# One step of a hybrid mLSTM and sparse-attention layer: sample steps, gate spread, last norm and head norm rearranged

## The chip, the cores and the metric

The kernel runs on one core of a Trainium2 chip. The metric is the device time of one execution in microseconds (us). The engines are TensorE (PE: matmuls; its weight loads are PEld), VectorE (DVE), ScalarE (ACT), GpSimd (POOL) and SyncE (SP), which issues most DMAs. Each runs its own list of instructions in order and waits on semaphores.

## What is computed

One inference step of a one-layer decoder trunk: 512 prompt tokens and 8 sample sequences of 4 tokens (together 544 columns), model width 1024, in float32.

```python
z = x @ w_in + b_in
qk = silu(causal_dwconv(m_qk, mconv_prev))
h, c, n, m = mlstm_chunkwise(q, k, v, ig, log_sigmoid(f))
mix_m = sigmoid(m_o) * head_norm(h, mlstm_norm_w)
o_c, o_s, o_w = nsa_attend(...)
mix = concat(mix_m, g0*o_c + g1*o_s + g2*o_w)
x1 = layer_norm(ALPHA*x + mix @ w_out, ln1)
u = causal_dwconv(x1 @ w_up + b_up, fconv_prev)
y = layer_norm(ALPHA*x1 + (gelu(u_a)*u_b) @ w_down, ln2)
```

`head_norm` subtracts the mean over the 64 entries of a head and divides by the root of the variance. The mLSTM runs in chunks with exponential gates; attention has a compressed, a selected and a window branch. The prompt attends to itself; each sample sequence attends to 2048 past tokens that lie in a paged cache, 16 pages each, found by a page table.

## The kernel before, in words

Activations lie with the feature on partitions and the token on columns. Each large product is made of three products of values that were split into a high part (ACT, `high`, L495) and a low remainder (DVE, `low`, L498). `split_lo(n)` makes the low part of the weight tile n.

**The w_in stage.** 27 tiles of 128 output columns (`ZT`), 48 matmuls each over 8 k-steps (L1881 and L1883 are the two column halves). The sample's attention is cut into small steps, `decode_half(g, i, h)`: g counts pairs of sequences, i the pages' turn, h halves of a turn. `halves_of_tiles` (L188) hands these steps out: `HALVES[n]` lists, for tile n, pairs of a k-step and a step; PE runs the step ahead of that k-step of the tile. Tiles 5 to 20 have five each, at k = 0, 2, 3, 5, 7; the tail (tiles 21 to 26) four each, at 0, 2, 4, 6. PE's part of a step transposes a page (L1925, L1933), compresses it (L1945), and multiplies scores (L1956, L1964) and values (L1995, L1999, L2033). DVE's part is `past_scores` (L1268 to L1278), `window_probs` (L1263), `select` (the top 16 blocks; L1299 to L1315) and `selected_probs` (L1322); ACT has copies and the exponentials (L873).

DVE's loop over n (L1366) runs all steps of `HALVES[n]`, then `split_lo(n+2)`, and then what tile n leaves: `rows_out(n)`, or for the eight tiles that feed the causal convolution `rows_conv` (L1148), which waits until PE has finished tile n and ACT has copied it. So what PE needs early in tile n+1 stands behind `rows_conv(n)`. ACT's loop is: high part of tile n+2, the steps of tile n+1 around the sigmoid or copy of tile n.

POOL issues half of the cache pages as DMAs (L553: two pages' 192 KB pieces, L581: the 64 KB pieces) in the order of the page turns, SP the other half and the weights.

**The pair loop.** 32 pairs of a query block and a head pair (`PAIRS`, m = 0 to 34 with a lag of 2; query block i = m // 8, key width 128(i+1)). For each m PE multiplies scores (L2220) into PSUM, DVE makes the logits (L1428, L1432), ACT the exponential (L978), DVE divides and gates (`gated`, L1438 to L1441), PE transposes the probabilities (L2230), ACT copies them (L987), and PE multiplies the values (L2204). `mixed(i)` (L1446) copies a finished query block. Between the pairs runs the prompt's mLSTM in four chunks c of 128 tokens, one of `exponents, states, scores, values` at each m. `exponents(c)` (L2251) spreads gates over the heads: `gl` (40 rows) times `rows`, 512 columns into each of two banks (L2260). POOL fills `rows` with masks of ones and gate maxima (`masked_rows`, L724). DVE then centres the heads (`centred_heads`) and sums their variance (`head_variance`) within the loop.

Behind the loop: ACT takes the root of the variance (L1009), DVE the reciprocal (L1549) and one multiply over all four chunks (L1550), PE transposes the heads (L2329), and DVE applies the norm weight and the output gate (L1555). Then comes the sample's mLSTM, a chain of small instructions from L1561 on. The output projection starts with the attention half of `mixt`; the mLSTM half gets its high (ACT) and low (DVE, `mixed_low`, L1613) parts when the sample's mLSTM is done (`sd_end`).

**The last norm.** `inverse` (L1738) takes the reciprocal deviation per token and makes diagonal matrices of it on DVE; PE's `spread` (L2412) multiplies them by ones, so that every partition has the row; DVE multiplies all 8 tiles by it (two instructions each, L1862 and L1863, from PSUM); ACT applies weight and bias (L1127), and SP stores.

## Time and profile before

| | us |
|---|---|
| median of 3 runs | 925.68 |
| lowest and highest run | 924.83 and 926.03 |
| the profiled execution's own time | 931.38 |
| its span on the core | 929.4 |

The profile was taken from one execution, so its rows add up to its span of 929.4 us, with 2.0 us around it; the median of the runs is what is predicted. In a timeline a row gives the start (us from the span's start), the time until the end of the last of the merged instructions, the engine, the line, the operation, what it writes and reads, the shapes, the count, and in brackets the idle time of the engine before it with what ended that. PEclk in a window is the clock that TensorE was granted, as a share of its full 2.4 GHz; 0.50 is its lower level. An engine that is idle costs nothing unless another waits for it.

### The profile page before, as it was taken

Reading aid. Unit: us, or ns where it says so; the run is one execution under the profiler, and the core shown is the slowest. Engines: PE = TensorE matmul, PEld = TensorE weight load, DVE = VectorE, ACT = ScalarE, POOL = GpSimd, SP = SyncE. Lnnn points to the kernel's source line nnn. Section 1 sums busy time; section 2 is a strip of 40 time slices with the busy share of each in tenths; the row PEclk is TensorE's granted clock in tenths of the full one; section 3 lists DMA queues with packets and bytes.
Section 4 is the critical chain, followed back from the end, with each engine's and each line's share of the span. In section 5 each row is a group of like instructions: output and inputs, shape, how many; then the busy total and the mean of one; then the engine's idle time right before and its main releaser. Section 6 shows DMA issues by size and latency. Waiting matters only on the chain.

```text
span 929.4 us, 20070 instructions
## 1 busy us (share of the span) xinstructions
PE 865.3 (93%) x7843; PEld 784.5 (84%) x7843; DVE 594.2 (64%) x1227; ACT 406.0 (44%) x769; POOL 134.6 (14%) x248
## 2 busy tenths in 40 slices
PE   6999989898988899897889999999999999999994
PEld 6998878777877666665769999999999999999993
DVE  4622336541433687877887678888888888755556
ACT  4332345543523233477233355655555556222213
POOL 2022213253432200000010011111111111000000
PEclk9999989899989577999689999999999999999997
DMA  9267686677566000000214245222222222223212
GB/s 325 71 214 241 228 282 216 211 229 229 154 213 227 2 1 1 1 1 8 98 47 130 89 159 181 92 92 81 80 92 91 92 85 73 91 80 94 87 58 96
DMA packets 54888, 112.46 MB, mean 121 GB/s; under 512 B 7089, under 2 KB 32466, under 8 KB 54282
## 3 DMA queue, kind: packets, MB, share of 16 engines
q1 hardware_dynamic: 47074, 90.54, 29.7%
q0 software_dynamic: 6528, 17.83, 6.2%
q10 hardware_dynamic: 1192, 2.81, 0.8%
q8 instruction: 62, 1.02, 0.4%
q14 instruction: 32, 0.26, 0.1%
HBM read 105.54 MB, written 12.40 MB: 127 GB/s over the span
## 4 chain that ended last, share of the span: by engine, by line
PE 80%; DVE 10%; issue 4%; DMA 2%; ACT 2%; POOLq 2%; POOL 0%; ACTq 0%; SPq 0%; DVEq 0%
PE q L1883 32%; PE q L1881 29%; PE q L2204 2%; PE q L2220 2%; PE q L2230 2%; PE q L1945 1%; POOLq L517 1%; DVE xt L1428 1%; PE q L1933 1%; DMA arena<-in_pool 1%; PE q L2294 1%; DVE xt L1441 1%; PE q L1999 1%; PE q L1956 1%; PE q L2194 1%
## 5 line engine op out<-in xcount | busy, mean ns | idle before, releaser
L498 DVE TENSOR_TENSOR wring_r<-wring,whi_r 128x1024 fp32r<-128x1024 f32 (+1 forms) x101 | 120.2, 1191 | 162.3 <-ACT whi_r L495 162.0
L1881 PE MATMUL q<-arena_r,whi_r 128*128 128x256 f32 x712 | 212.4, 298 | 11.9 <-DVE wring_r L498 8.9
L1883 PE MATMUL q<-arena_r,whi_r 128*128 128x288 f32 (+1 forms) x712 | 214.1, 301 | 0.0
L1883 PE MATMUL q<-arena_r,wring_r 128*128 128x288 f32 (+1 forms) x712 | 213.7, 300 | 0.0
L1881 PE MATMUL q<-arena_r,wring_r 128*128 128x256 f32 x712 | 202.8, 285 | 0.0
L495 ACT ACTIVATE whi_r<-wring 128x1024 fp32r<-128x1024 f32 (+1 forms) x101 | 104.4, 1035 | 212.9 <-PE q L1883 212.5
L1883 PE MATMUL q<-xt_r,whi_r 128*128 128x290 f32 (+1 forms) x552 | 166.1, 301 | 0.0
L1881 PEld LDWEIGHTS q<-arena_r,whi_r 128*128 128x128 f32 x712 | 137.4, 193 | 23.4 <-DVE wring_r L498 8.9
L1881 PE MATMUL q<-xt_r,whi_r 128*128 128x256 f32 x552 | 157.0, 284 | 0.0
L1881 PEld LDWEIGHTS q<-arena_r,wring_r 128*128 128x128 f32 x712 | 137.5, 193 | 0.0
L1883 PEld LDWEIGHTS q<-arena_r,whi_r 128*128 128x128 f32 x712 | 137.5, 193 | 0.1
L1883 PEld LDWEIGHTS q<-arena_r,wring_r 128*128 128x128 f32 x712 | 137.2, 193 | 0.0
L1881 PEld LDWEIGHTS q<-xt_r,whi_r 128*128 128x128 f32 x552 | 106.4, 193 | 0.0
L1883 PEld LDWEIGHTS q<-xt_r,whi_r 128*128 128x128 f32 x552 | 106.1, 192 | 0.0
L987 ACT ACTIVATE whi<-q 128x128 f32<-128x128 f32 (+3 forms) x64 | 24.9, 436 | 67.3 <-PE q L2230 67.2
L553 POOL DMA_DIRECT2D arena<-in_pool x64 | 34.7, 542 | 132.3 <-PE q L1945 66.1
L826 ACT ACTIVATE mixt<-q 128x512 f32<-128x512 f32 x40 | 23.9, 598 | 68.0 <-PE q L1933 56.9
L1883 PE MATMUL q<-zt_r,whi_r 128*128 128x288 f32 x176 | 51.9, 297 | 0.0
L1881 PE MATMUL q<-zt_r,whi_r 128*128 128x256 f32 x176 | 49.0, 280 | 0.0
L763 POOL COPY smem<-zt 128x2 f32<-128x2 f32 x42 | 8.8, 211 | 247.1 <-ACT zt L1097 247.1
L581 POOL DMA_DIRECT2D arena<-in_pool x64 | 34.4, 537 | 53.8 <-issue 25.1
L1096 ACT ACTIVATE zt<-cst,sm 128x512 f32<-128x512 f32 x42 | 30.5, 727 | 26.5 <-DVE cst L1800 26.5
(458 smaller groups left out, 1564.0 us busy)
## 6 DMA issues: line engine op xcount, KB each, us to landing
wring<-in_w_up SPq DMA_DIRECT2D x42, 512.0 KB, 3.4
wring<-in_w_in SPq DMA_DIRECT2D x27, 512.0 KB, 5.0
arena<-in_pool SPq DMA_DIRECT2D x64, 192.0 KB, 3.5
arena<-in_pool POOLq DMA_DIRECT2D x64, 192.0 KB, 4.3
wring<-in_w_down SPq DMA_DIRECT2D x24, 448.0 KB, 3.2
arena<-in_pool SPq DMA_DIRECT2D x64, 64.0 KB, 2.2
arena<-in_pool POOLq DMA_DIRECT2D x64, 64.0 KB, 2.6
wring<-in_w_out SPq DMA_DIRECT2D x8, 512.0 KB, 7.1
```

Of the source, the lines that this page charges most:

```text
L495: return eng.activation(out, src, ACT.Copy)
L498: return eng.tensor_tensor(out, src, hi.bitcast(F32), ALU.subtract)
L553: eng.dma_start(pages[:, o % PAGE_RING, :], rows[k][:, 0:384]).then_inc(pg_land[o % PAGE_RING], 16)
L581: eng.dma_start(home[:, s, :], rows[s][:, 384:512]).then_inc(land, 16)
L826: act.activation(skt[i % SG], t, ACT.Copy).then_inc(nd_te, 1)
L987: act.activation(ptb[:, m % 2, g, 0:w], bank[4 + g][:, 0:w], ACT.Copy).then_inc(np_te, 1)
L1096: act.activation(u[:, 2:514], t[:, 0:T], ACT.Identity, bias=b, scale=-1.0)
L1881: pe.matmul(out[:, 0, 0:HALF], w, x[:, 0:HALF], start=(kk == 0 and n == 0), stop=(end and n == 2))
L1883: mm = pe.matmul(out[:, 1, 0:width - HALF], w, x[:, HALF:width], start=(kk == 0 and n == 0), stop=(end and n == 2))
L2204: return pe.matmul(bank[6][p, 128 * j:128 * j + 128], v, probs, start=start, stop=stop, skip_group_check=True)
L2220: mm = pe.matmul(bank[g][:, 0:w], q_of(GQ * g + j, i), zt[64 * g:64 * g + 64, (Z_SK, Z_WK)[k], 0:w], start=True, stop=True)
L2230: mm = pe.transpose(bank[4 + g][:, 128 * kk:128 * kk + 128], pb[:, m % 3, g, 128 * kk:128 * kk + 128], ident)
```

## The change

It has four parts.

A. The tail's steps get other k-steps and tiles (`places`), and DVE's loop over n now runs the steps of tile n+1, those with k up to 2 ahead of `split_lo(n+2)` and of tile n's rows, the others behind them.

B. `gl` and `rows` get a copy in partitions 64 to 103, so the two products of L2260 read different row halves: rows 0 to 39 for bank 2, rows 64 to 103 for bank 3. POOL writes each half's masks.

C. In the last norm ACT makes the diagonals and copies the spread row from PSUM to SBUF; DVE multiplies each tile by it in one instruction.

D. The prompt mLSTM's head norm and gating move into the pair loop: ACT's root at m = 20, DVE's reciprocal and the four chunks' multiply at m = 22 to 25, PE's transposes at m = 26 to 29 (into banks 2 and 3), DVE's gating and ACT's high parts at m = 27 to 30, DVE's low parts before the last `mixed`. Behind the sample's mLSTM only the 32 sample columns are split, in one instruction each.

```diff
@@ -193,8 +193,10 @@
     for n, x in enumerate(body):
         t = len(body) // (TAIL - FIRST)
         out[FIRST + n // t].append(((0, 2, 3, 5, 7)[n % t], x))
-    for n, x in enumerate(tail):
-        out[TAIL + n // 4].append(((0, 2, 4, 6)[n % 4], x))
+    places = [(0, 1, 3, 5, 7), (0, 2, 4, 7), (4, 6), (0, 1, 3, 5, 7), (0, 2, 4, 6), (0, 2, 4)]
+    order = iter(tail)
+    for n, at in enumerate(places):
+        out[TAIL + n] = [(k, next(order)) for k in at]
     return out
@@ -234,7 +236,7 @@
         gfx = sb("gfx", [64, NT])
         gf = gfx[0:8, :]
         dsc = sb("dsc", [128, 1256])
-        gl = sb("gl", [40, NT])
+        gl = sb("gl", [104, NT])
         gi = gl[0:8, :]
         ga = sb("ga", [8, NT])
         gmx = sb("gmx", [40, T])
@@ -294,7 +296,7 @@
         comb = smem[:, 3072:3592].rearrange("p (q t e) -> p q t e", q=2, t=4)
         sq = smem[:, 3592:4104].rearrange("p (h d) -> p h d", h=H)
         carried = zt[:, Z_G, 0:520].rearrange("p (s t e) -> p s t e", s=2, t=4)
-        rows = mixt[0:40, 0:4, :].rearrange("p k c -> p (k c)")[:, 0:2048].rearrange("p (s c) -> p s c", s=2)
+        rows = mixt[0:104, 0:4, :].rearrange("p k c -> p (k c)")[:, 0:1024].rearrange("p (s c) -> p s c", s=2)
         hc = zt[:, Z_MV:Z_MV + 4, :].rearrange("p k c -> p (k c)")[:, 0:2048].rearrange("p (j h d) -> p j h d", j=4, h=H)
         wv = zt[:, Z_SV:Z_CV + 1, :].rearrange("p k c -> p (k c)")[:, 0:2080].rearrange("p (i h c) -> p i h c", i=4, h=H)
@@ -701,7 +703,8 @@
             pool.memset(ga[:, 0:T], 1.0).then_inc(prep, 1)
             pool.memset(gl[:, :], 0.0).then_inc(gl_set, 1)
             pool.wait_ge(gl_set, 1)
-            pool.memset(gl[32:40, :], 1.0).then_inc(gl_set, 1)
+            pool.memset(gl[32:40, :], 1.0)
+            pool.memset(gl[96:104, :], 1.0).then_inc(gl_set, 1)
             pool.wait_ge(gl_set, 2)
             pool.memset(qb, 0.0).then_inc(nd_z, 1)
             issued = [0]
@@ -717,17 +720,22 @@
             pool.memset(rows, 0.0).then_inc(gl_set, 1)
             pool.wait_ge(gl_set, 3)
             for s in range(2):
-                pool.tensor_copy(by_block(rows[0:8, s]).rearrange("p (q t) c -> p q t c", q=2),
-                                 bc(by_head(ident[0:8, 0:8]), 128)).then_inc(ml_rc, 1)
-            pool.wait_ge(ml_rc, 2)
+                for q in range(2):
+                    pool.tensor_copy(by_block(rows[64 * q:64 * q + 8, s]),
+                                     bc(by_head(ident[0:8, 0:8])[:, q], 128)).then_inc(ml_rc, 1)
+            pool.wait_ge(g_rdy, 1)
+            pool.tensor_copy(gl[64:72, 0:T], gi[:, 0:T]).then_inc(ml_rc, 1)
+            pool.wait_ge(ml_rc, 5)
             def masked_rows(c):
                 if c >= 2:
                     pool.wait_ge(ml_d, c - 1)
                     pool.wait_ge(ml_wv, c + 1)
-                pool.tensor_tensor(by_block(rows[32:40, c % 2]).rearrange("p (q t) c -> p q t c", q=2),
-                                   gm_neg[:, 128 * c:128 * c + 128].unsqueeze(1).unsqueeze(1).broadcast_to([8, 2, 4, 128]),
-                                   bc(by_head(ident[32:40, 32:40]), 128), ALU.mult).then_inc(ml_r, 1)
+                for q in range(2):
+                    last = pool.tensor_tensor(by_block(rows[64 * q + 32:64 * q + 40, c % 2]),
+                                              gm_neg[:, 128 * c:128 * c + 128].unsqueeze(1).broadcast_to([8, 4, 128]),
+                                              bc(by_head(ident[32:40, 32:40])[:, q], 128), ALU.mult)
+                last.then_inc(ml_r, 1)
                 pool.wait_ge(ml_r, c + 1)
             for c in range(2):
@@ -1005,8 +1013,12 @@
                     cmp_exp(i)
                 if m >= 8 and c == 0:
                     cmp_probs_t(i - 1)
-            act.wait_ge(ml_n, QT)
-            act.activation(var[:, :], var[:, :], ACT.Sqrt, bias=epsc[:, :], scale=1.0 / HD).then_inc(ml_sd, 1)
+                if m == 4 * QT + 4:
+                    act.wait_ge(ml_n, QT)
+                    act.activation(var[:, :], var[:, :], ACT.Sqrt, bias=epsc[:, :], scale=1.0 / HD).then_inc(ml_sd, 1)
+                if 0 <= m - 27 < 4:
+                    act.wait_ge(ml_mx, m - 26)
+                    high(act, mix_hi[0][:, m - 27, 0:T], mixt[:, m - 27, 0:T]).then_inc(m_hi, 1)
             act.wait_ge(np_mx, QT)
@@ -1025,8 +1037,7 @@
             act.wait_ge(sd_end, 1)
-            for k in range(4):
-                high(act, mix_hi[0][:, k, :], mixt[:, k, :]).then_inc(m_hi, 1)
+            high(act, mix_hi[0][:, :, T:NT], mixt[:, 0:4, T:NT]).then_inc(m_hi, 1)
             def shifted(n):
                 act.wait_ge(ln_pe, pe_stat(n, "first"))
@@ -1122,6 +1133,14 @@
             act.activation(mean[:, T:NT], q4[2][:, 1, HALF:HALF + NS], ACT.Copy).then_inc(ln_act, 1)
             act.activation(s4[:, 0:1], epsc[:, :], ACT.Sqrt)
             root(1)
+            act.wait_ge(ln_dve, 4)
+            dg = scaled[0]
+            for c in range(QT):
+                act.activation(dg[:, 128 * c:128 * c + 128], ident, ACT.Copy, scale=tok5[:, c:c + 1])
+            act.activation(dg[:, T:NT], ident[:, 128 - NS:128], ACT.Copy, scale=tok5[:, 4:5]).then_inc(ln_act, 1)
+            act.wait_ge(ln_pe, pe_stat(1, "spread"))
+            act.activation(rstd[:, 0:T], bank[6], ACT.Copy)
+            act.activation(rstd[:, T:NT], bank[7][:, 0:NS], ACT.Copy).then_inc(ln_act, 1)
             for m in range(KD):
                 act.wait_ge(ln_u, m + 1)
                 act.activation(xt[:, m, :], xt[:, m, :], ACT.Identity, bias=vec("ln2_b", m),
@@ -1364,7 +1383,9 @@
                     to_mix(p - 1)
             for n in range(ZT):
-                for _, half in HALVES[n]:
+                steps = HALVES[n + 1] if n + 1 < ZT else []
+                soon = [half for at, half in steps if at <= 2]
+                for half in soon:
                     decode_half(*half)
                 if n == 4:
                     rows_out(n)
@@ -1385,6 +1406,8 @@
                     table_rows()
                 if n == 3:
                     gate_columns()
+                for _, half in steps[len(soon):]:
+                    decode_half(*half)
             def token_columns(i):
                 dve.wait_ge(tok_t, 3 * i + 1)
@@ -1543,18 +1566,22 @@
                     centred_heads((m - 6) // 4)
                 if 6 <= m < 4 * QT + 6 and m % 4 == 3:
                     head_variance((m - 7) // 4)
+                c = m - 22
+                if c == 0:
+                    dve.wait_ge(ml_sd, 1)
+                    link(dve.reciprocal(var[:, :], var[:, :]))
+                if 0 <= c < QT:
+                    dve.tensor_tensor(hc[:, c, :, :], hc[:, c, :, :], bc(var[:, 8 * c:8 * c + 8], HD),
+                                      ALU.mult).then_inc(ml_hn, 1)
+                t = m - 27
+                if 0 <= t < 4:
+                    dve.wait_ge(ml_t, t + 1)
+                    dve.scalar_tensor_tensor(out=mixt[:, t, 0:T], in0=bank[2 + t % 2], scalar=vec("norm_w", t),
+                                             in1=zt[:, Z_MO + t, 0:T], op0=ALU.mult, op1=ALU.mult).then_inc(ml_mx, 1)
+            for n in range(4):
+                dve.wait_ge(m_hi, n + 1)
+                low(dve, mixt_lo[:, n, 0:T], mixt[:, n, 0:T], mix_hi[0][:, n, 0:T])
             mixed(QT - 1)
-            dve.wait_ge(ml_sd, 1)
-            link(dve.reciprocal(var[:, :], var[:, :]))
-            dve.tensor_tensor(hc[:, :, :, :].rearrange("p j h d -> p (j h) d"),
-                              hc[:, :, :, :].rearrange("p j h d -> p (j h) d"), bc(var[:, :], HD),
-                              ALU.mult).then_inc(ml_hn, 1)
-            for t in range(4):
-                dve.wait_ge(ml_t, t + 1)
-                dve.scalar_tensor_tensor(out=mixt[:, t, 0:T], in0=bank[t % 2], scalar=vec("norm_w", t),
-                                         in1=zt[:, Z_MO + t, 0:T], op0=ALU.mult, op1=ALU.mult).then_inc(ml_mx, 1)
             s = lambda c: s32[:, 8 * c:8 * c + 8]
             dve.wait_ge(sd_qz, 1)
@@ -1611,9 +1638,8 @@
             dve.tensor_tensor(DN, DN, QN, ALU.add).then_inc(sd_dve, 1)
             def mixed_low(n):
-                dve.wait_ge(m_hi, n + 1)
-                h, k = (1, n) if n < 4 else (0, n - 4)
-                low(dve, mixt_lo[:, 4 * h + k, :], mixt[:, 4 * h + k, :], mix_hi[h][:, k, :]).then_inc(m_lo, 1)
+                dve.wait_ge(m_hi, 4 + n + 1)
+                low(dve, mixt_lo[:, 4 + n, :], mixt[:, 4 + n, :], mix_hi[1][:, n, :]).then_inc(m_lo, 1)
             for n in range(4):
                 mixed_low(n)
@@ -1657,8 +1683,8 @@
             last.then_inc(sd_end, 1)
-            for n in range(4, KD):
-                mixed_low(n)
+            dve.wait_ge(m_hi, KD + 1)
+            low(dve, mixt_lo[:, 0:4, T:NT], mixt[:, 0:4, T:NT], mix_hi[0][:, :, T:NT]).then_inc(m_lo, 4)
             for h in range(4):
                 expand(h)
             dve.wait_ge(sd_in, 48)
@@ -1738,6 +1764,9 @@
             def inverse(n):
                 dve.wait_ge(ln_act, act_stat(n, "root"))
+                if n == 1:
+                    dve.reciprocal(tok5[:, :], tok5[:, :]).then_inc(ln_dve, 1)
+                    return
                 link(dve.reciprocal(tok5[:, :], tok5[:, :]))
                 dg = scaled[0]
                 dve.tensor_tensor(by_block(dg[:, 0:T]), ident.unsqueeze(1).broadcast_to([128, 4, 128]),
@@ -1857,10 +1886,9 @@
             for m in range(3, KD):
                 last = centred(m)
             link(last)
-            dve.wait_ge(ln_pe, pe_stat(1, "spread"))
+            dve.wait_ge(ln_act, 8)
             for m in range(KD):
-                dve.tensor_tensor(xt[:, m, 0:T], xt[:, m, 0:T], bank[6], ALU.mult)
-                dve.tensor_tensor(xt[:, m, T:NT], xt[:, m, T:NT], bank[7][:, 0:NS], ALU.mult).then_inc(ln_u, 1)
+                dve.tensor_tensor(xt[:, m, :], xt[:, m, :], rstd, ALU.mult).then_inc(ln_u, 1)
         @block.tensor
         def _(pe):
@@ -2257,8 +2285,8 @@
                     pe.wait_ge(tok_v_ev, QT + 1)
                     pe.wait_ge(tok_k_ev, 2 * QT + 2)
                 for q in range(2):
-                    mm = pe.matmul(bank[2 + q], gl[:, token_rows(c)], rows[:, c % 2, 512 * q:512 * q + 512],
-                                   start=True, stop=True)
+                    p = slice(64 * q, 64 * q + 40)
+                    mm = pe.matmul(bank[2 + q], gl[p, token_rows(c)], rows[p, c % 2, :], start=True, stop=True)
                 mm.then_inc(ml_d, 1)
             def states(c):
@@ -2295,6 +2323,15 @@
                                        tv[:, c, 2 * t + q, :], start=True, stop=True)
                 mm.then_inc(ml_v, 1)
+            def turned_heads(t):
+                pe.wait_ge(ml_hn, QT)
+                if t >= 2:
+                    pe.wait_ge(ml_mx, t - 1)
+                for j in range(QT):
+                    mm = pe.transpose(bank[2 + t % 2][:, 128 * j:128 * j + 128],
+                                      hc[:, j, 2 * t:2 * t + 2, :].rearrange("p h d -> p (h d)"), ident)
+                mm.then_inc(ml_t, 1)
             mlstm = (exponents, states, scores, values)
             for m in range(PAIRS + LAG + 1):
                 i, c = m // 8, m % 8
@@ -2309,6 +2346,8 @@
                     cmp_keys_and_values()
                 if 2 <= m < 4 * QT + 2:
                     mlstm[(m - 2) % 4]((m - 2) // 4)
+                if 26 <= m < 30:
+                    turned_heads(m - 26)
                 if m >= 8 and c == 2:
                     cmp_values(i - 1)
                 if m >= LAG + 1:
@@ -2321,16 +2360,6 @@
                     cmp_transposed(i)
             pe.wait_ge(np_mx, QT)
-            pe.wait_ge(ml_hn, 1)
-            for t in range(4):
-                if t >= 2:
-                    pe.wait_ge(ml_mx, t - 1)
-                for j in range(QT):
-                    mm = pe.transpose(bank[t % 2][:, 128 * j:128 * j + 128],
-                                      hc[:, j, 2 * t:2 * t + 2, :].rearrange("p h d -> p (h d)"), ident)
-                mm.then_inc(ml_t, 1)
             b7, b5, b4 = bank[7], bank[5], bank[4]
             half = lambda h: slice(64 * (h % 2), 64 * (h % 2) + 64)
             pe.matmul(b7[0:32, 0:8], k32("trib"), gcol[0:32, 80:88], start=True, stop=True).then_inc(sd_pe, 1)
@@ -2410,7 +2439,10 @@
                 token_means(norm_rows[0][2], bank[7]).then_inc(ln_pe, 1)
             def spread(n):
-                pe.wait_ge(ln_dve, 2 * n + 2)
+                if n == 0:
+                    pe.wait_ge(ln_dve, 2)
+                else:
+                    pe.wait_ge(ln_act, 7)
                 pe.matmul(bank[6], ones, scaled[0][:, 0:T], start=True, stop=True)
                 pe.matmul(bank[7][:, 0:NS], ones, scaled[0][:, T:NT], start=True, stop=True).then_inc(ln_pe, 1)
```

## Rows read from the trace of the kernel before

**Rows 1.** The page: busy time and instructions of each engine; the costliest group

```profile
PE 865.3 (93%) x7843; PEld 784.5 (84%) x7843; DVE 594.2 (64%) x1227; ACT 406.0 (44%) x769; POOL 134.6 (14%) x248
...
L498 DVE TENSOR_TENSOR wring_r<-wring,whi_r 128x1024 fp32r<-128x1024 f32 (+1 forms) x101 | 120.2, 1191 | 162.3 <-ACT whi_r L495 162.0
```

**Rows 2.** Waits of PE, 0 to 292 us: total us, times, longest us

```profile
PE q L1964 <- DVE smem L1275: 4.3, 1, 4.3
PE q L2033 <- DVE smem L1322: 4.0, 1, 4.0
PE q L1925 <- DVE smem L1278: 3.4, 1, 3.4
PE q L1933 <- DMA arena<-in_pool: 2.6, 3, 1.5
PE q L1995 <- DVE arena L1266: 2.2, 1, 2.2
```

**Rows 3.** Windows: us, busy (x count) PE, PEld, DVE, ACT, POOL, PEclk, DMA share, GB/s

```profile
128.84:135.66 6.82, 5.40 (x25) 5.40 (x26) 1.37 (x3) 1.42 (x8) 0.55 (x1) 0.50 0.91 373
197.11:200.51 3.40, 3.40 (x34) 3.07 (x36) 0.00 (x0) 0.40 (x1) 2.00 (x4) 0.50 0.64 200
306.34:337.04 30.70, 27.81 (x163) 20.68 (x165) 19.79 (x71) 8.25 (x33) 2.86 (x2) 0.50 0.00 1
399.41:409.41 10.00, 9.59 (x78) 5.38 (x78) 8.96 (x33) 8.07 (x24) 0.00 (x0) 1.00 0.01 2
```

**Rows 4.** Timeline of PE, tile 13

```profile
123.01 1.07 PE L1956 MATMUL q<-mixt,arena 128*32 128x512 f32 x8
```

**Rows 5.** Timeline of DVE, tile 13

```profile
129.39 0.61 DVE L1275 TENSOR_SCALAR smem<-q,arena 128x384 f32<-128x384 f32 x1
```

**Rows 6.** Timeline of DVE, tile 16

```profile
167.62 0.75 DVE L1275 TENSOR_SCALAR smem<-q,arena 128x512 f32<-128x512 f32 x1
```

**Rows 7.** DMA view, 160 to 172 us: KB each, median us to landing

```profile
arena<-in_pool POOLq DMA_DIRECT2D x4, 192.0 KB, 5.8
```

**Rows 8.** Timeline of POOL's queue, 148 to 232 us

```profile
162.08 1.15 POOL L553 DMA_DIRECT2D arena<-in_pool  x2 [1.07 <-issue]
...
182.15 1.14 POOL L553 DMA_DIRECT2D arena<-in_pool  x2 [3.04 <-PE q L1945]
...
188.66 1.15 POOL L553 DMA_DIRECT2D arena<-in_pool  x2 [1.07 <-PE q L1945]
```

**Rows 9.** Timeline of DVE, tile 23

```profile
259.04 1.82 DVE L1322 TENSOR_SCALAR smem<-smem,sm 128x512 f32<-128x512 f32 x5
```

**Rows 10.** Timeline of PE in the pair loop

```profile
302.31 1.88 PE L2260 MATMUL q<-mixt,gl 40*128 40x512 f32 x4
...
402.66 1.13 PE L2220 MATMUL q<-zt 64*128 64x512 f32 x4 [0.40 <-DVE xt L1432]
```

**Rows 11.** Timeline of POOL ahead of the pair loop

```profile
289.62 0.16 POOL L736 MEMSET arena<- 128x32 f32 x1 [5.47 <-PE q L1883]
```

**Rows 12.** Timeline of DVE late in the pair loop

```profile
418.19 0.69 DVE L1428 CUSTOM_DVE_ANT_0 xt<-q,arena 128x512 f32<-128x512 f32 x1 [2.48 <-PE q L2220]
```

**Rows 13.** Timeline of all engines, end of the pair loop to the output projection

```profile
436.32 1.28 ACT L1009 ACT_TABLE_LOAD   x1
...
437.50 0.69 DVE L1446 COPY mixt<-q 128x512 f32<-128x512 f32 x1 [4.39 <-PE q L2204]
...
437.61 0.33 ACT L1009 ACTIVATE var<-var,epsc 128x32 f32<-128x32 f32 x1
...
438.48 2.29 DVE L1550 TENSOR_TENSOR zt<-zt,var 128x2048 f32<-128x2048 f32 x1
...
444.87 0.22 DVE L1561 COPY zt<-zt 128x128 f32<-128x128 f32 x1
...
468.86 0.58 PE L1881 MATMUL q<-arena_r,whi_r 128*128 128x256 f32 x1 [3.06 <-DVE mixt_r L498]
```

**Rows 14.** Timeline of ACT at the end

```profile
920.89 5.98 ACT L1127 ACTIVATE xt<-xt,col 128x544 f32<-128x544 f32 x8 [5.25 <-DVE xt L1863]
```

## The prediction

> **What bounds the kernel now.** I read the page's busy times first, then PE's waits up to 292 us, the granted clock after each wait, the other queues around the waits, and at last the pair loop and its end. TensorE is busy 93% of the span [rows 1], so a change saves time only where PE stands still, where it runs at half clock, or where it has less to do. The projection w_in (27 tiles, 0 to 290 us) carries the sample's attention steps between its k-steps, and PE's waits there are mostly for VectorE (DVE): 4.3, 4.0, 3.4 and 2.2 us for four sample steps [rows 2] (the 8.9 us at the start is not touched). Each of the four waits is followed by a stretch at clock 0.50, the lower level of 1.2 GHz: 6.82 us after each of the three long ones (the first stands for them) and 3.40 us after the short one [rows 3]. Work that is PE's own takes half as long at 2.4 GHz, so a 6.82 us stretch loses another 3.4 us.
>
> **A: sample steps first.** In iteration n DVE now does the early steps (k up to 2) of tile n+1 ahead of split_lo(n+2) and rows_conv(n), and the rest behind them.
>
> First wait, tile 13. PE's scores begin at 123.01 and their transposes follow at 124.0 [rows 4]; past_scores (L1275, L1278) runs only from 129.39 [rows 5], with no idle before it, straight behind rows_conv(12). It was queue order alone. The step now stands ahead of rows_conv: −3.4 for the wait and −3.4 for the clock, **−6.8**.
>
> Second wait, tile 16. past_scores(1,0) runs at 167.62 without idle before it [rows 6]; select(0) and rows_conv(15) stand ahead. Moved up, DVE would be done before PE asks. But the next pages come from GpSimd's (POOL) queue: beat (1,5) is issued at 162.08 [rows 8], and a 192 KB page issued there takes 5.8 us to land [rows 7], to about 167.9. PE would reach it at about 166 (164.1, where it now stops, and some 2 us of products). So of 4.3 about 1.9 returns as a wait for DMA, and I keep the half clock behind it: 4.3 + 3.4 − 1.9 − 3.4 = **−2.4**. Bounds: 0 (PE waits for the page all that time) and −7.7 (the pages come earlier because PE frees their buffers earlier).
>
> Third wait, tile 18, 2.2 us [rows 2] and 1.7 of clock. It goes, but from 182.15 POOL issues without pause, 6.5 us for one beat [rows 8] up to 222, and PE already waits three times, 2.6 us in all, for pages [rows 2]. PE gets to these pages earlier and waits longer. I take **0**, bounds 0 and −3.9.
>
> Fourth wait, tile 23. select(1) on DVE and the exponential on ScalarE (ACT) come first, and the probabilities follow only at 259.04 [rows 9]. The new places put select ahead, into tile 22, and probs into tile 23 with its PE user in tile 24. −4.0 −3.4, and +0.8 since the exponential now stands ahead of ACT's sigmoid and table for the next eviction: **−6.6**. split_lo(n+2), queued behind the moved steps, hides under a tile of about 6 us. Should that cover fail, PE would wait up to its mean of 1.19 us [rows 1] once a tile.
>
> Sum of A: −6.8 − 2.4 + 0 − 6.6 = **−15.8**; bounds −9 and −25.8 (everything goes).
>
> **B: the spread in two row halves.** Two products with 40 rows of contraction become two that stand in different row halves of the array. They take 1.88 us at full clock [rows 10]; the nearest products that already pair row halves are four records of 64x512 in 1.13 us [rows 10], for as many columns. So a pair takes about 1.0, and saves 0.9 at full and 1.8 at half clock. There are four (m = 2, 6, 10, 14), the second and fourth within half-clock stretches such as 306.34 to 337.04 [rows 3]. In the first and third DVE ends the step, so I count 0 there, and −1.6 for each of the others: **−3.2**; bounds 0 and −5.4. POOL makes four masks instead of two and one more copy, but has 5.47 us idle before its next work [rows 11]; without that cover it would cost 2 us once.
>
> **C: last norm.** The diagonal and the copy of the spread go to ACT, DVE multiplies 8 tiles from SBUF in one instruction each. ACT's 8 closing products already set the pace, 5.98 us after an idle of 5.25 [rows 14]; ACT's five small diagonals and two copies take about what DVE's did. **−0.2**, bounds −1 and +0.5.
>
> **D: head norm into the pair loop.** Taken out behind the loop: from DVE's last mix copy at 437.50 to the start of the sample chain at 444.87 lie 7.4 us [rows 13], of which about 1.2 stay (the copy and a POOL memset): −6.2. Later PE's restart at 468.86 waits 3.06 us for four highs and lows over all 544 columns [rows 13]; the change leaves the 32 sample columns there in one piece each, and I take half of it: −1.6. Together −7.8.
>
> Put in: ACT's Sqrt at m = 20 stands between exponentials, so it needs two table loads of 1.28 us [rows 13] and about 0.3, 2.9 in all. DVE gets the reciprocal and four quarters of the 2.29 us multiply [rows 13] at m = 22 to 25, 2.6 in all, and at m = 27 to 30 four passes as the 0.69 us copy at 437.50 [rows 13], 2.8. PE gets four groups of transposes, each under the 1.13 of [rows 10]; ACT four highs in its idle time. Together 8.3 us on ACT or DVE. The loop runs in lockstep there: PE's scores wait for DVE's logits (0.40 at 402.66 [rows 10]), and PE is busy 9.59 of 10.00 us [rows 3]. There is slack only where PE alone ends a step, 2.48 us before 418.19 [rows 12]. DVE's 4.39 us idle before 437.50 [rows 13] takes the four lows but not PE's delay. I walked the steps: the loop ends 5.8 us later, and 1.0 more where a wait of some 2 us for the delayed exponential halves the clock. So +6.8 − 7.8 = **−1.0**. Bounds: −6.4 (both idle times absorb all but 1.4) and +4 (nothing absorbed, and a half-clock stretch: 8.3 + 3.4 − 7.8).
>
> Of the table loads the trace shows 1.28 us with the next instruction 1.29 us after the load's start (436.32 and 437.61 [rows 13]), and so I count no more. The Trainium skill (ScalarE: Activation LUTs, section "What ACT_TABLE_LOAD costs") puts a switch at 2.66 us, since a drain goes with each, and its section on table sets advises against mixing exponentials and roots as this change does; by that the loop would end 2.8 us later and D would be +1.8. The row disagrees on the drain and decides.
>
> **Sum.** −15.8 − 3.2 − 0.2 − 1.0 = −20.2. The profiled execution took 931.38 (span 929.4, 2.0 around it), 5.7 above the median of 925.68; it would become 911.2. On the median: **905.5**.
>
> **Rivals.**
> (1) All of A: the pages come earlier too, since PE frees them earlier. −25.8 instead of −15.8: 895.5. For it: three of the four waits name DVE alone [rows 2]. Against: POOL's unbroken issue [rows 8].
> (2) The pages bind: PE's gain before 222 us is all given back as DMA waits, and only the fourth wait's −6.6 stays. 914.7. For it: PE waits for pages at the end of that stretch even now. Against: in tile 13 the pages were there, for PE waits for DVE alone.
> (3) Slower: D's delay in the loop drops PE to half clock and lockstep keeps it there. PE is nearly always busy there at full clock (9.59 of 10.00 [rows 3], taken for the 34 us from 403 to 437), so they would grow by about 30: 935.5. It decides from two thirds of the stretch at 1.2 GHz (20.2 of 30). For it: one such stretch lasted 30.70 us in this very loop [rows 3]. Against: the clock stays at 1.00 from 399.41 to 409.41 [rows 3], though PE waits 0.40 there [rows 10].
> (4) The change doesn't do what it says: the two halves run one after the other. B is 0: 908.7.
> (5) A switch holds ACT for as long again as its load: 2 x 1.28 = 2.6 more in the lockstep, 908.1. Against: ACT went on at once at 437.61 [rows 13]. The drain of the Trainium skill's page named above would do this.
>
> **How the numbers follow.** Forecast 0.46, (1) 0.12, (2) 0.20, (3) 0.05, (4) 0.09, (5) 0.08. The likeliest case gives the time, 905.5; its own range is 898 to 913. To hold 8 in 10 the range reaches to rival (1) below and past (2), with some of D's upper bound, above: 895 to 917. Faster by over 0.2% (1.85 us, about what a measurement can tell from no change): every case but (3), less 0.03 for several terms at their upper bounds at once: 0.92. Within 0.2%: 0.03. Slower: (3), 0.05.
>
> **What would show it.** Right: PE's waits for L1275, L1278, L1266 and L1322 gone from the first 292 us; PE's waits for pages grown from 2.6 to some 6 us with the 6.5 us beat kept; tile 13 and 23 at full clock; the two L2260 products of a step starting together; two table loads around m = 20; the loop's end some 7 us later against its start, and the sample chain 1.2 us behind it. Wrong: a DVE wait before another tile (a moved step blocks split_lo), long half-clock stretches after m = 21, or the two L2260 products in sequence.

## The result and the profile after

The changed kernel takes 916.63 us (median of 4 runs, 913.87 to 918.23) against 925.65 for the kernel before: a ratio of 0.9905 with a 95% interval of 0.988 to 0.9929. That is 9.0 us less; 20.2 were forecast, and 916.63 lies inside the range of 895 to 917 only just. In a second set of runs the unchanged files gave 915.30 against 926.04, 0.9877 (0.9839 to 0.9914). The change is worth some 9 to 11 us.

The profiled execution, though, went from 931.38 to 913.87, its span from 929.4 to 911.8: 17.6 us, not far from the forecast. Both facts have to be explained.

The busy times on the page of the changed kernel, beside [rows 1]:

```profile
PE 852.7 (94%) x7843; PEld 774.7 (85%) x7843; DVE 591.4 (65%) x1221; ACT 409.5 (45%) x779; POOL 136.9 (15%) x256
```

PE's waits up to 279 us, where the pair loop begins, beside [rows 2] (L1961 is the page transpose that was L1933, L2027 the selected values that were L1999):

```profile
PE q L1961 <- DMA arena<-in_pool: 5.5, 7, 1.8
PE q L2027 <- DMA arena<-in_pool: 4.3, 2, 3.5
```

All four waits for DVE's sample steps are gone. Waits for pages grew from 3.4 us to 9.8, and one of them, 3.5 us, stands at a place where none was forecast. The DVE timeline of tile 13, beside [rows 5]:

```profile
125.15 0.62 DVE L1294 TENSOR_SCALAR smem<-q,arena 128x384 f32<-128x384 f32 x1 [5.66 <-PE q L1984]
...
125.88 1.22 DVE L500 TENSOR_TENSOR wring_r<-wring,whi_r 128x1024 fp32r<-128x1024 f32 x1
127.21 0.58 DVE L1172 TENSOR_SCALAR mixt<-mixt,col 128x568 f32<-128x568 f32 x1
```

and POOL's queue, beside [rows 8]:

```profile
174.89 1.14 POOL L555 DMA_DIRECT2D arena<-in_pool  x2 [2.79 <-PE q L1973]
...
181.42 1.15 POOL L555 DMA_DIRECT2D arena<-in_pool  x2 [1.09 <-PE q L1973]
```

past_scores (L1294) now waits for PE, and not PE for it; split_lo (L500) and rows_conv (L1172) stand behind. POOL's beat is still 6.5 us (174.89 to 181.42), but it started 7.3 us sooner than the 182.15 of [rows 8], as much as PE was ahead at the start of tile 18: the row names PE as what POOL waits for, so the queue moved with PE.

From the starts of the 27 tiles, and of the same steps later, in both first traces (a minus is sooner): tiles 0 to 12 +1.0; tile 13 −6.0; tile 16 −2.3; tiles 17 to 20 with their page waits −4.0; tile 23 −5.7; tile 24 **+4.0**; small rests, together −13.0 at tile 26. In the pair loop −4.7 up to m = 22, then +7.4 up to the last mix copy; from there to the output projection −7.7, and −0.3 at its second half; last norm +0.65. Sum −17.6.

### The profile page after: what moved, and what is told of

Its sections match the earlier page's. It is cut to its first block, busy times and chain, and to the rows that moved or that the text cites. A ratio compares the mean times of both kernels' runs of the same rounds, so it can differ in the third digit from the quotient of the medians.

```text
span 911.8 us, 20084 instructions
## 1 busy us (share of the span) xinstructions
PE 852.7 (94%) x7843; PEld 774.7 (85%) x7843; DVE 591.4 (65%) x1221; ACT 409.5 (45%) x779; POOL 136.9 (15%) x256
## 4 chain that ended last, share of the span: by engine, by line
PE 77%; DVE 9%; DMA 4%; issue 3%; SPq 3%; ACT 3%; POOLq 1%; ACTq 0%; POOL 0%; DVEq 0%
PE q L1911 32%; PE q L1909 29%; DMA arena<-in_pool 4%; PE q L1973 2%; PE q L2232 2%; DVE xt L1451 1%; PE q L1961 1%; PE q L2248 1%; SPq L583 1%; SPq L519 1%; PE q L2258 1%; DVE xt L1464 1%; PE q L2027 1%; PE q L2322 1%; PE q L1984 1%
## 5 line engine op out<-in xcount | busy, mean ns | idle before, releaser
L500 DVE TENSOR_TENSOR wring_r<-wring,whi_r 128x1024 fp32r<-128x1024 f32 (+1 forms) x101 | 120.5, 1194 | 119.1 <-ACT whi_r L497 118.8
L1909 PEld LDWEIGHTS q<-arena_r,wring_r 128*128 128x128 f32 x712 | 136.1, 191 | 0.0
L1911 PEld LDWEIGHTS q<-arena_r,wring_r 128*128 128x128 f32 x712 | 135.8, 191 | 0.0
```

The lines of the kernel that those rows point to most:

```text
L500: return eng.tensor_tensor(out, src, hi.bitcast(F32), ALU.subtract)
L1909: pe.matmul(out[:, 0, 0:HALF], w, x[:, 0:HALF], start=(kk == 0 and n == 0), stop=(end and n == 2))
L1911: mm = pe.matmul(out[:, 1, 0:width - HALF], w, x[:, HALF:width], start=(kk == 0 and n == 0), stop=(end and n == 2))
```

## Experiments

All were timed beside fresh runs of the kernel before. The medians, and the ratios to it with their 95% intervals:

| kernel | us | ratio |
|---|---|---|
| before, again | 925.87 | 0.9996 (0.9966 to 1.0027) |
| changed, again | 915.30 | 0.9877 (0.9839 to 0.9914) |
| changed, bias rows two tiles later | 920.65 | 0.9947 (0.9922 to 0.9972) |
| changed, bias rows two tiles sooner | 914.71 | 0.9874 (0.9841 to 0.9907) |
| changed, bias rows in eight pieces | 914.75 | 0.9872 (0.9821 to 0.9922) |
| A alone | 918.64 | 0.9925 (0.989 to 0.996) |
| changed without B | 919.88 | 0.9924 (0.9893 to 0.9954) |
| changed without C | 914.22 | 0.9885 (0.9839 to 0.9932) |
| changed without D | 916.74 | 0.9891 (0.9853 to 0.9929) |
| changed, tail places as before | 913.30 | 0.9888 (0.9825 to 0.9951) |
| eight pieces, without C | 914.65 | 0.9869 (0.9822 to 0.9916) |
| tail places as before, without C | 914.86 | 0.986 (0.9823 to 0.9897) |

### The same two kernels, traced again

No edit. 

> The kernel before, unchanged, for a second trace. My theory: the terms of the prediction held from trace to trace (span 929.4 to 911.8, 17.6 us), but the first profiled execution of the kernel before lay 5.7 us over the median of its runs, mostly because PE stood at 1.2 GHz longer than usual (mean clock 0.938); so this trace has a span of 922 to 926, a mean clock above 0.945, and shorter half-clock stretches than the first, with the same DVE waits in tiles 13, 16 and 23. Rival: the profiled execution is long because it is profiled; then the span is again 928 to 930 while the timed runs stay at 925.6.

> The changed kernel, unchanged, for a second trace. Its runs spread over 4.4 us (913.87 to 918.23) where those of the kernel before spread over 1.2. My theory: the spread comes from PE's new waits for pages in tiles 16 to 25, whose landing differs between executions and with it the clock; the trace then differs from the first by 1 to 5 us in those tiles and by under 1 us from the output projection on. Rival: the spread is in the pair loop, where lockstep and clock interact; then tiles 5 to 26 agree within 1 us and the loop differs by 2 to 5 us. Median 916 to 917 by both.

The kernel before had a span of 924.6 at a mean clock of 0.953, in place of 929.4 at 0.938. PE's waits up to 292 us in this trace:

```profile
PE q L1964 <- DVE smem L1275: 4.4, 1, 4.4
PE q L2033 <- DVE smem L1322: 4.0, 1, 4.0
PE q L1925 <- DVE smem L1278: 3.3, 1, 3.3
PE q L1995 <- DVE arena L1266: 2.2, 1, 2.2
```

Its windows at half clock behind the waits of tiles 13, 16, 18 and 23, and one in the pair loop (first the stretch, then its length and PE's busy time):

```profile
130.56:133.97 3.41, 3.21 (x15) 3.22 (x16) 0.14 (x1) 0.60 (x1) 0.55 (x1) 0.50 1.00 424
168.11:171.52 3.41, 3.41 (x17) 3.41 (x17) 0.00 (x0) 2.64 (x4) 0.00 (x0) 0.50 0.14 51
195.41:198.82 3.41, 3.41 (x28) 2.68 (x27) 0.00 (x0) 0.60 (x1) 1.30 (x3) 0.50 0.79 246
256.85:263.68 6.83, 4.91 (x33) 4.24 (x33) 3.37 (x8) 2.61 (x4) 0.00 (x0) 0.50 0.62 225
355.84:362.67 6.83, 6.83 (x33) 5.79 (x34) 3.59 (x15) 1.70 (x7) 0.00 (x0) 0.50 0.00 0
```

The waits for DVE are the same to 0.1 us; what follows them is not. Behind the first two the half clock lasted 3.41 us in place of 6.82, and in the pair loop 6.83 in place of 13.64. So the theory holds for the clock: 4.8 us between two executions of one program, 3.5 of them between tile 26 and the output projection. The rival (profiling makes it longer) falls. In the 23 fresh runs beside it the kernel before spread from 921.2 us, at a mean granted clock of 0.956, to 932.2, at 0.942, so the first trace, 931.38, stood at the upper end of what this kernel does, and the 925.68 beside it in the middle. What sets the length of a stretch is not shown.

The second trace of the changed kernel has a span of 914.9, 3.1 us more than the first: 2.5 us of it by tile 21, 0.6 at tile 24, and nothing to speak of behind, as the theory had it. Its waits for pages are 6.2 (L1961) and 7.2 us (L2027) over the same stretch.

Between the two second traces the difference is 9.7 us, as in the runs: −8.7 by tile 26, −2.3 in the loop up to m = 22, +7.4 up to its last mix copy, −6.7 from there to the output projection, +0.6 in the last norm.

### The bias rows' DMA: later, sooner, in pieces

In the changed kernel the 2.5 MB copy of the bias rows (`relrow`) goes out on ACT's queue ahead of the value pages of tile 24; before it went out at 256.50, when the value pages issued so far had nearly all landed. The ACT timeline of the changed kernel, the PE timeline, and its DMA view from 240 to 253 us (KB each, median us to landing):

```profile
240.40 0.75 ACTq L952 DMA_DIRECT2D relrow<-relone  x1
```

```profile
252.79 0.71 PE L2027 MATMUL q<-arena,cst 128*32 128x128 f32 x16 [3.53 <-DMA arena<-in_pool]
```

```profile
relrow<-relone ACTq DMA_DIRECT2D x1, 2560.0 KB
arena<-in_pool SPq DMA_DIRECT2D x10, 64.0 KB, 4.5
...
wring<-in_w_in SPq DMA_DIRECT2D x1, 512.0 KB, 10.8
```

The same view of the kernel before, from 246 to 256.5 us, ahead of its copy:

```profile
wring<-in_w_in SPq DMA_DIRECT2D x2, 512.0 KB, 3.6
arena<-in_pool SPq DMA_DIRECT2D x11, 64.0 KB, 1.9
```

and, from 256 to 272 us, beside it:

```profile
arena<-in_pool SPq DMA_DIRECT2D x8, 64.0 KB, 5.3
```

Beside the copy pages of 64 KB take 4.5 us in place of 1.9, a weight tile 10.8 in place of 3.6. In the kernel before, the pages behind the copy were as slow (5.3), but PE didn't wait for them there. Three edits move that copy:

```diff
-                if n == TAIL + 1:
+                if n == TAIL + 3:
```

> The changed kernel with the 2.5 MB DMA of the bias rows (relrow, on ACT's queue) issued two tiles later (iteration TAIL + 3 in place of TAIL + 1). In the changed kernel it is issued at 240.40, while the value pages for tile 24 are in flight, and the last of them takes 8.2 us in place of about 2, so PE waits 3.5 us. My theory: that DMA is what delays them; the wait of 3.5 us and the half clock behind it (1.7) go, so 4 to 5 us less than the changed kernel, about 912. Rival: the value pages are late because SP issues them late (queue order and buffers freed by PE); then the wait stays and the time is that of the changed kernel, 916 to 917.

With the copy at 260.99 tile 24 was free of it (tile 25 started 5.1 us sooner against tile 24), but PE's waits then read

```profile
PE q L2197 <- DVE arena L1415: 9.5, 2, 7.0
```

The bias table that the pair loop needs is read from these rows, and came late; DVE waited for it at the loop's first logits:

```profile
281.70 0.29 DVE L1451 CUSTOM_DVE_ANT_0 xt<-q,arena 128x128 f32<-128x128 f32 x1 [7.38 <-DMA arena<-relrow]
```

Between tile 26 and the output projection 11.8 us were lost, and it takes 920.65 in all. So the copy caused the wait in tile 24, as the theory said; the total was missed, since it overlooked who reads the rows next.

```diff
-                if n == TAIL + 1:
+                if n == TAIL - 1:
```

> The changed kernel with the 2.5 MB DMA of the bias rows issued two tiles sooner (iteration TAIL - 1), ahead of the value pages and with more time for the table that the pair loop loads from it. Two tiles later, the wait in tile 24 went (tile 25 started 5.1 us sooner against the changed kernel) but the pair loop's first table came 11.8 us late. My theory: issued early it delays neither; the 3.5 us wait for pages at tile 24 with its half clock and the 2.5 us wait of PE for L1415 at the start of the loop both go, 5 to 8 us less than the changed kernel: 908 to 911. Rival: the same bytes then collide with the last key pages and the earlier value pages, and PE waits as much in tiles 20 to 23: 915 to 917.

The trace spans 908.3 us, but the median is 914.71. Tile 24 gave back 2.9 us of the 5.0 that it had lost between the second traces. The rest went to another wait: a weight tile issued meanwhile was slow to land, ACT stood 3.46 us at its high part, and PE waited for a copy behind it on ACT (L889). From this trace's waits, and from its DMA view from 222 to 247 us:

```profile
PE q L2027 <- ACT cst L889: 2.8, 1, 2.8
PE q L2197 <- DVE arena L1415: 2.5, 1, 2.5
```

```profile
arena<-in_pool SPq DMA_DIRECT2D x20, 64.0 KB, 4.4
wring<-in_w_in SPq DMA_DIRECT2D x2, 512.0 KB, 7.9
```

The 2.5 us at the start of the loop stayed. It was put down to this DMA; that part of the theory falls. Its cause is a table load, shown below with the tail's places.

```diff
-                if n == TAIL + 1:
+                if FIRST <= n < FIRST + H:
...
-                    act.dma_start(relrow.ap(), relone.ap().unsqueeze(1).broadcast_to([H, 128, NREL])).then_inc(rel_out, 16)
+                    r = n - FIRST
+                    act.dma_start(relrow.ap()[r:r + 1],
+                                  relone.ap()[r:r + 1].unsqueeze(1).broadcast_to([1, 128, NREL])).then_inc(rel_out, 16)
```

> The changed kernel with the 2.5 MB DMA of the bias rows cut into eight of 320 KB, one in each of the iterations 5 to 12 of ACT, far from the value pages of the tail. Issued whole at 222.56 it still ran beside the value pages and a weight tile (11.1 us to land, PE waited 2.8 us in tile 24). My theory: whole, it takes a share of the DMA engines for some 25 us wherever it stands, and that is what tile 24 pays; in pieces among tiles with room it costs nothing, both the wait in tile 24 and the 2.5 us wait for the bias table at the start of the loop are gone, 5 to 7 us less than the changed kernel: 909 to 911. Rival: the pieces collide with the key pages of tiles 6 to 13, which PE then waits for, or tile 24 waits for its value pages all the same: 914 to 917.

Tile 24 is clean: tile 25 starts 5.7 us sooner against tile 24 than in the second trace of the changed kernel, and the pages of 64 KB land in 2 us again. But 2.9 us went in tiles 7 to 11, where the pieces run, and waits for key pages grew to 9.2 us. Part of that can be chance: a second trace with pieces (without C, below) lost 2.2 us there, but so did one without them, 1.9 (the copy two tiles later). Waits, and DMA view from 243 to 256 us:

```profile
PE q L1963 <- DMA arena<-in_pool: 9.2, 13, 2.3
...
PE q L2029 <- DMA arena<-in_pool: 1.3, 2, 1.1
```

```profile
arena<-in_pool SPq DMA_DIRECT2D x12, 64.0 KB, 2.0
```

So the wait in tile 24 is this copy's: it went with the copy two tiles later and in pieces, and in part with the copy two tiles sooner. Yet none of the three places gained in the runs: all three end within the changed kernel's spread or above it.

### A alone, and the tail's places

All other parts as before, and then, in the changed kernel, the old places:

```diff
-    places = [(0, 1, 3, 5, 7), (0, 2, 4, 7), (4, 6), (0, 1, 3, 5, 7), (0, 2, 4, 6), (0, 2, 4)]
-    order = iter(tail)
-    for n, at in enumerate(places):
-        out[TAIL + n] = [(k, next(order)) for k in at]
+    for n, x in enumerate(tail):
+        out[TAIL + n // 4].append(((0, 2, 4, 6)[n % 4], x))
```

> The kernel before with part A alone. In the second trace of the kernel before the waits were the same (4.4, 4.0, 3.3 us for DVE) but the half-clock stretches behind three of them 3.4 us and not 6.8. My theory: A gives its waits at that smaller price and pays 3.5 us and half clock at tile 24: 5.0 + 2.5 + 0 + 2 = 9 to 10 us, so 916 to 918 for A alone, nearly the whole change. Rival: A gives 4 to 5 us and B and D the rest: 921 to 922.

> The changed kernel with the tail's steps at their old places (DVE's order, B, C and D kept). My theory: with the old places select, exponential and probabilities stand one step closer together, so PE waits again 1 to 3 us for the probabilities in tile 23, but less at tile 24, since the value pages have as much more time; together the same within 2 us, 915 to 918. Rival: DVE's order alone removes the wait in tile 23 and the new places only bring the one in tile 24; then it is 3 to 5 us faster than the changed kernel, 911 to 913.

A alone takes 918.64, 7.8 us off the 926.45 of its set, out of 9 to 11 for the whole change: most of it, and 0.6 above the 916 to 918 expected. With the old places PE waits 1.9 us for the probabilities again, and less for pages; the median, 913.30, can't be told from the changed kernel's:

```profile
PE q L2025 <- DMA arena<-in_pool: 3.5, 3, 2.2
PE q L2059 <- DVE smem L1339: 1.9, 1, 1.9
```

The new order in DVE's loop is what gains; of the new places no gain could be measured.

The places also have a cost. In these timelines ACT loads a function table (ACT_TABLE_LOAD, 1.28 us) whenever an exponential follows a sigmoid, or the reverse. The new places put the sample's last exponential ahead of tile 23's sigmoid on ACT (240.39 and 243.83); it was behind it before (256.49 and 252.21). So the table that ACT holds when the pair loop begins is the sigmoid's, and the loop's first exponential needs a load. In the changed kernel (ACT's load, DVE's wait for that exponential, and PE's for the DVE copy behind it):

```profile
283.43 1.28 ACT L986 ACT_TABLE_LOAD   x1
...
285.64 0.17 DVE L1461 RECIPROCAL xt<-xt 128x2 f32<-128x2 f32 x1 [1.73 <-ACT xt L986]
...
287.10 2.53 PE L2197 MATMUL q<-cst,zt 128*32 128x128 f32 x12 [2.49 <-DVE arena L1415]
```

and, with the old places, PE's same wait:

```profile
PE q L2195 <- DVE arena L1413: 1.1, 1, 1.1
```

The ten traces with the new places all have this load and this wait of 2.5 us; the four without them (the kernel before twice, and the two runs with old places) have no load and a wait of 1.1. Counted from the loop's first logits, those of m = 3 come 0.7 and 1.1 us later in the two traces of the changed kernel than in the one with only the places undone.

### B, C and D taken out

B undone is L2260 as it was, with `gl` and `rows` in one set of partitions. 

> The changed kernel without part B (the gate spread again one product after the other). My theory: B is worth 2 to 4.5 us where PE bounds the loop: two L2260 products take 1.9 us at full and 3.7 at half clock in place of about 1.0 and 2.0, the logits at m = 15 come 2 to 4.5 us later against the start of the loop than in the changed kernel, 917 to 920. Rival: it is hidden behind DVE and POOL; the loop's first half is the same within 0.5 us, 915 to 917.

First at half, then at full clock, the products in the changed kernel:

```profile
292.87 1.92 PE L2289 MATMUL q<-mixt,gl 40*128 40x512 f32 x4
...
346.99 1.03 PE L2289 MATMUL q<-mixt,gl 40*128 40x512 f32 x4
```

and without B:

```profile
291.65 3.62 PE L2282 MATMUL q<-mixt,gl 40*128 40x512 f32 x4
...
329.77 1.88 PE L2282 MATMUL q<-mixt,gl 40*128 40x512 f32 x4
```

They run side by side, and the forecast's rival (4) is out. Against the loop's first logits, those of m = 15 come 4.8 us later without B than in the first trace of the changed kernel, and 3.9 remain at m = 24. The time is 919.88, at the upper end of the theory. But that B is worth 4 us is not shown: from the first logits to those of m = 22 the ten traces with B take 100.9 to 107.2 us and the four without it 104.4 to 106.8, and the intervals of the two ratios overlap (0.9893 to 0.9954 without B, 0.9839 to 0.9914 with it).

C undone is the last norm as quoted in the diff. 

> The changed kernel without part C (last norm as before). From the start of DVE's reciprocal to ACT's first closing instruction it was 5.04 us before and 5.69 after. My theory: C costs 0.65 us, so this trace shows 5.0 to 5.1 there; in the time 0.6 less than the changed kernel, which the runs can't tell from nothing. Rival: the difference is the clock of that stretch and not C: 5.4 to 5.8 here too.

The timeline (DVE's reciprocal and ACT) of the changed kernel's last norm, then the same of the kernel without C:

```profile
897.57 0.18 DVE L1768 RECIPROCAL sm<-sm 128x5 f32<-128x5 f32 x1
897.79 1.28 ACT L1139 ACTIVATE cst<-cst,sm 128x128 f32<-128x128 f32 x4 [0.43 <-DVE sm L1768]
898.98 0.31 ACT L1140 ACTIVATE cst<-cst,sm 128x32 f32<-128x32 f32 x1
901.72 0.60 ACT L1142 ACTIVATE dsc<-q 128x512 f32<-128x512 f32 x1 [2.43 <-PE q L2447]
902.21 0.19 ACT L1143 ACTIVATE dsc<-q 128x32 f32<-128x32 f32 x1
903.26 5.96 ACT L1146 ACTIVATE xt<-xt,col 128x544 f32<-128x544 f32 x8 [0.86 <-DVE xt L1891]
```

```profile
896.60 0.18 DVE L1759 RECIPROCAL sm<-sm 128x5 f32<-128x5 f32 x1
901.64 5.96 ACT L1138 ACTIVATE xt<-xt,col 128x544 f32<-128x544 f32 x8 [5.26 <-DVE xt L1881]
```

From reciprocal to closing product 5.69 us with C and 5.04 without: C costs 0.65. All eight traces with C have 5.69 there, all six without it 5.04 or 5.05. ACT needs 1.5 us for the five diagonals where DVE's two took 0.8, and then 0.7 for two copies that stand on the path.

D undone puts the head norm behind the loop again. 

> The changed kernel without part D (head norm and gating again behind the pair loop; A, B, C kept). My theory: D gives back in the loop what it saves behind it: the loop ends about 7 us sooner and the sample chain starts about 7.7 us later after the loop's end, so 916 to 918, within 1.5 us of the changed kernel. Rival: the lockstep costs more than the chain saves in a typical execution, and without D the kernel is faster, 910 to 914.

916.74 against 915.30 in the same set: no difference that the runs can tell. The traces tell the two halves apart: from the logits of m = 22 to the last mix copy the four traces without D take 39.4 us and the ten with it 46.7; from that copy to the output projection the four take 20.9 to 22.4 and the ten 14.1 to 15.1. In the changed kernel, the roots and the end of the loop (compare [rows 13]):

```profile
378.50 1.28 ACT L1018 ACT_TABLE_LOAD   x1
379.80 0.32 ACT L1018 ACTIVATE var<-var,epsc 128x32 f32<-128x32 f32 x1
...
380.89 1.28 ACT L986 ACT_TABLE_LOAD   x1
382.19 0.62 ACT L986 ACTIVATE xt<-xt 128x384 f32<-128x384 f32 x1
...
427.23 0.69 DVE L1469 COPY mixt<-q 128x512 f32<-128x512 f32 x1 [1.99 <-PE q L2232]
...
428.40 0.23 DVE L1588 COPY zt<-zt 128x128 f32<-128x128 f32 x1 [0.49 <-POOL zt L758]
```

Each load holds ACT 1.30 us, with no further pause. The chain starts 1.17 us after the copy (1.2 forecast, 7.4 before).

### Two combinations

The first is the changed kernel with the bias rows in eight pieces and without C.

> The same, and part C undone (the last norm as before; with C the stretch from the reciprocal to ACT's first closing instruction was 5.69 us, without it shorter). My theory: 0.5 to 1 us less than with C, 908 to 910, and faster than both kernels. Rival: no difference from C within what the runs can tell, and no gain from the pieces: 914 to 917.

The second is the changed kernel with the tail's old places and without C.

> DVE's new order, B and D, with the tail's old places and the last norm as before: what the runs so far leave of the change. My theory: the old places cost 1.9 us in tile 23 and save as much at tile 24, and without C the last norm is 0.65 us shorter, so 912 to 915, 11 to 13 us under the kernel before and not over the changed kernel. Rival: the 913.3 us with the old places was a lucky set of four runs; then 915 to 917.

They take 914.65 and 914.86: the first missed its theory and came out where its rival put it, the second lies at the upper end of its theory. Each is over 1% faster than the kernel before by the medians, and neither can be told from the changed kernel (915.30, and 916.63 in its first set). None of the runs points to a version that is clearly faster than the changed one.

## Why the prediction missed

**The step that failed first is the one from the profiled execution to the median.** The sum was made against 931.38, and its difference was carried over: it "would become 911.2", and the median 905.5. The profiled execution did become 913.87. But the half-clock stretches, priced as if each were fixed to its wait, change in length from one execution to the next with the waits unchanged (6.82 and 3.41 us behind the same wait); the first trace had long ones. Of the 11.1 us by which 905.5 fell short, 5.7 is what that execution lay above the median of its kernel, 2.8 what the changed kernel's lay below its own, and 2.7 lies in the terms.

**The second is in A's fourth term**, and it shows in the second pair of traces, whose 9.7 us are what the runs show: of the 10.5 us that the forecast has too much there, 7.1 are A's, and 5.9 are lost in this one term: 0.7 is left of 6.6. That the first pair came within 2.7 us of the sum is partly luck, since misses of either sign cancel in it.

**A, 15.8 forecast.** 13.0 in the first pair of traces up to tile 26, 8.7 in the second. The lower bound of 9 was not added up from A's terms: their own bounds add to 13.4.
- First wait: forecast 6.8. 6.0 and 5.0 measured. The price of the clock was also taken too high within the trace: half of the stretch's 6.82 us, though PE was busy in only 5.40 of it [rows 3]. Half of that, 2.7, and the 3.36 of the wait make the 6.0; in the second trace 3.3 and half of 3.21 make 4.9.
- Second wait: 2.4 forecast, 2.3 in the first pair, 0.8 in the second, where pages were later. The wait for the page came where it was put.
- Third: 0 forecast; 4.0 and about 3.7. It was said that POOL issues without pause from 182.15 and so keeps its times; but the row for 182.15 itself shows POOL waiting 3.04 us for PE [rows 8], and it started sooner by as much as PE was ahead. Here rival (1) was right.
- Fourth: 6.6 forecast. 5.7 came in tile 23 in both pairs, and tile 24 took back 4.0 and 5.0. **This is the term that was wrong in kind.** The sum counted what DVE and ACT do in these steps, but not the DMA that stands behind the exponential on ACT's queue. It kept its place behind the exponential, so it moved with it, and went out ahead of value pages that had been issued ahead of it before: PE waited 3.53 us for them. Nor did it count that the exponential, now ahead of the sigmoid, leaves a table load of 1.28 us to the pair loop's first exponential; +0.8 was put in for the sigmoid and its table in tile 23 alone.

**B, 3.2 forecast**: the loop up to m = 22 gained 4.7 and 2.3 between the pairs, with the loss by the table load and other half-clock stretches in these figures, so B's own share is not shown. The price of one pair held: 1.03 us at full and 1.92 at half clock in place of 1.88 and 3.62 (0.9 and 1.8 saved forecast, 0.85 and 1.70 measured).

**C, 0.2 saved forecast**: 0.65 lost, just past the upper bound of 0.5. "About what DVE's did" was not worked out from a row, and the two PSUM copies were left off the path.

**D, 1.0 saved forecast**: 7.4 added in the loop (6.8 forecast) and, behind it, 8.0 saved in the first pair and 6.7 in the second (7.8 forecast). Of the 6.8, 1.0 stood for a half-clock stretch that did not come, so the walk through the lockstep, 5.8, was 1.6 short. The reading of the table loads held: 1.30 us from load to next instruction, twice. The Trainium skill's 2.66 us per switch (ScalarE: Activation LUTs, "What ACT_TABLE_LOAD costs") is not what these rows show.

**The rivals.** (1) came true for the third wait alone; (2) in part: waits for pages rose from 3.4 to 9.8 us, but the earlier waits' gains were not all returned, so that its 914.7 lies near the measured time is chance. (3), (4) and (5) didn't happen: from 359 us to the loop's end at 427 the clock stayed at its upper level, though DVE, ACT and PE were delayed there.

## What to carry over

Before a gain is summed, ask how long the same stall takes in another execution: take a second trace of the unchanged kernel, and price a half-clock stretch by half of PE's busy time in it (2.7 us for the stretch of 6.82 in [rows 3]). When a step moves, list every queue entry that keeps its place behind it, and what the engine's next step will then find. Here a 2.5 MB copy that nobody had timed came along and took back 4 to 5 of the 5.7 us gained in tile 23, and a table load turned up at the start of the pair loop. Once the compute waits of this stage were gone, none of three places for the copy gained anything; removing its bytes is what is left to try (that wasn't tried).

## What had not been expected

The waits of PE for DVE repeat to 0.1 us between executions, but the half clock behind them doesn't: 6.82 and 3.41 us behind the same wait. With it, a kernel that spans 925 us spread over 11 us (921.2 to 932.2 in 23 runs), where the first four runs had spread over 1.2.

The copy of 2560 KB slows small transfers for long. Issued at 222.56 us, two tiles sooner, its queue still took 26.4% of the DMA engines' time from 222 to 247 us; by the median the pages of 64 KB took 4.4 us and the weight tiles of 512 KB 7.9, where the kernel before had 1.9 and 3.6 ahead of its copy.

A table load turned up away from the steps that were moved: the exponential and the sigmoid changed order in tile 23, and the load came 40 us later, at the start of the pair loop.
